# Gate and up units of a SwiGLU in pairs by a seven-product scheme

**Profiler page.** The page is one execution under the profiler, slowest core; times in us unless marked ns, Lnnn a source line. Parts: engine busy times, 40 slices in busy tenths (PEclk is TensorE's granted clock), DMA queues, the critical chain, the costliest instruction groups (busy, mean ns, idle before and its releaser), DMA issues.

```text
span 1422.4 us, 28663 instructions
## 1 busy us (share of the span) xinstructions
PE 1408.5 (99%) x11704; PEld 1383.5 (97%) x11704; DVE 780.1 (55%) x978; ACT 514.0 (36%) x779; POOL 172.3 (12%) x188
## 2 busy tenths in 40 slices
PE   8999999999999999999999999999999999999999
PEld 8999999999999999999998999999999999999999
DVE  4444444333347466576887899775554544443222
ACT  5322222222145445352143887643232222222111
POOL 1000000001100000007700110210245520000000
PEclk9999999999999999999999999999999999999999
DMA  6333333233423323228966675655368763323322
GB/s 180 90 88 90 94 96 89 83 109 105 120 76 102 89 59 89 71 77 297 310 210 211 197 187 152 195 167 167 89 176 208 212 157 88 88 87 94 96 85 82
DMA packets 271290, 187.29 MB, mean 132 GB/s; under 512 B 8081, under 2 KB 248177, under 8 KB 271105
## 3 DMA queue, kind: packets, MB, share of 16 engines
q1 hardware_dynamic: 258848, 151.56, 36.3%
q0 software_dynamic: 8928, 28.56, 7.7%
q10 hardware_dynamic: 3456, 6.39, 1.2%
HBM read 162.42 MB, written 17.77 MB: 127 GB/s over the span
## 4 chain that ended last, share of the span: by engine, by line
PE 85%; DVE 6%; ACT 3%; issue 2%; DMA 1%; SPq 1%; DVEq 0%; ACTq 0%; POOL 0%; POOLq 0%
PE ps L464 79%; PE ps L1992 2%; DVE w_lo L443 1%; DMA stage<-in_w_in 1%; DVE spl L1121 1%; PE ps L1768 1%; DMA gates_kept<-prod 1%; SPq L562 1%; PE ps L1797 1%; SPq L564 1%; PE ps L1962 1%; DVE spl_lo L1128 0%; DVE zd L1240 0%; ACT w_hi L438 0%; PE ps L1966 0%
## 5 line engine op out<-in xcount | busy, mean ns | idle before, releaser
L464 PE MATMUL ps<-xg_hi,w_hi 128*128 128x260 f32 x2512 | 512.1, 285 | 5.3 <-issue 3.9
L464 PE MATMUL ps<-xg_hi,w_lo 128*128 128x260 f32 x2512 | 506.6, 283 | 0.0
L464 PE MATMUL ps<-xg_lo,w_hi 128*128 128x260 f32 x2512 | 505.4, 283 | 0.0
L443 DVE TENSOR_TENSOR w_lo<-stage,w_hi 128x1024 fp32r<-128x1024 f32 (+1 forms) x229 | 296.6, 1295 | 250.9 <-ACT w_hi L438 246.0
L464 PEld LDWEIGHTS ps<-xg_hi,w_hi 128*128 128x128 f32 x2512 | 387.5, 189 | 13.7 <-issue 10.5
L464 PEld LDWEIGHTS ps<-xg_hi,w_lo 128*128 128x128 f32 x2512 | 387.6, 189 | 0.0
L464 PEld LDWEIGHTS ps<-xg_lo,w_hi 128*128 128x128 f32 x2512 | 387.0, 188 | 0.0
L438 ACT ACTIVATE w_hi<-stage 128x1024 fp32r<-128x1024 f32 (+1 forms) x229 | 237.2, 1037 | 308.3 <-PE ps L464 232.2
L464 PE MATMUL ps<-hid_hi,w_hi 128*128 128x260 f32 x704 | 141.9, 283 | 0.0
L464 PE MATMUL ps<-hid_hi,w_lo 128*128 128x260 f32 x704 | 141.5, 282 | 0.0
L464 PE MATMUL ps<-hid_lo,w_hi 128*128 128x260 f32 x704 | 141.3, 282 | 0.0
(11 more groups left out here) (312 smaller groups left out, 1433.5 us busy)
## 6 DMA issues: line engine op xcount, KB each, us to landing
stage<-in_w_in SPq DMA_DIRECT2D x69, 512.0 KB, 5.0
stage<-in_ffn_w_gate SPq DMA_DIRECT2D x44, 512.0 KB, 3.9
stage<-in_ffn_w_up SPq DMA_DIRECT2D x44, 512.0 KB, 3.9
stage<-in_ffn_w_down SPq DMA_DIRECT2D x32, 448.0 KB, 3.6
stage<-in_ffn_w_down SPq DMA_DIRECT2D x16, 512.0 KB, 3.9
pages<-in_cache_sb_k SPq DMA_DIRECT2D x32, 256.0 KB, 4.9
pages<-in_cache_sb_v SPq DMA_DIRECT2D x32, 256.0 KB, 3.8
gates<-gates_kept POOLq DMA_DIRECT2D x24, 260.0 KB, 4.0
```

What stands on the lines that cost most here:

```text
L443: nc.vector.tensor_tensor(low(u0)[:, 0:kt, :], stage[:, s, 0:kt, :], high(u0)[:, 0:kt, :].bitcast(F32), ALU.subtract).then_inc(unit_split, 1)
L464: mm = nc.tensor.matmul(out[:, h, :], wt[:, k, :], v[:, h * HALF:(h + 1) * HALF], start=start and k == 0 and n == 0, stop=stop and k == kt ...
```

**Old kernel.**

- time, median of 3 runs: 1422.95 us (1422.73 to 1425.06)
- profiled execution: span 1422.4 us; its own time is one of the three (1422.73, 1422.95, 1425.06 us), which one isn't recorded
- PE busy: 1408.5 us, 99%, 11704 matmuls
- DVE, ACT, POOL busy: 780.1 us (55%), 514.0 us (36%), 172.3 us (12%)
- DMA: 187.29 MB, mean 132 GB/s
- adding DMA `late_state<-late_outer`, 512 KB: 5.6 us from issue to landing
- gate weight unit, 512 KB: 3.9 us from issue to landing

**Reference program.**

```python
def rmsnorm(x, g):
    y = xf * lax.rsqrt(jnp.mean(xf * xf, axis=-1, keepdims=True) + EPS)
    return (y * g.astype(jnp.float32)).astype(x.dtype)

def swiglu(x, w_gate, w_up, w_down):      # 1024 x 2816, 1024 x 2816, 2816 x 1024
    return (jax.nn.silu(x @ w_gate) * (x @ w_up)) @ w_down

x = x + 1/2 * swiglu(rmsnorm(x, ffn1_norm), ...)
x = x + mix_layer(rmsnorm(x, mix_norm), ...)
x = x + 1/2 * swiglu(rmsnorm(x, ffn2_norm), ...)
...
# in the mixing layer, for the sampled tokens
h = h * da[..., None, None] + jnp.einsum("bgep,bgn->bgepn", xd, b_t)
```

**Patch.** The first two hidden tiles of each SwiGLU (four units) stay as they were. The other 40 units become 20 pairs, each pair two neighbouring column tiles of gate or of up. A pair is a 2 x 2 block product: column tile by row tiles (even and odd ones) by token halves. Seven products of 4 row tiles each replace eight (the form with `S1` to `S4` and `T1` to `T4`). Of the four weight sums, two are adding DMAs from SBUF to SBUF issued by GpSimd, two are GpSimd operations; all are made in place in the landed weights, once the quarter that they overwrite has been split. The moving operands are the normalised tokens and four combinations of them, made and split once at the start of each stage. Products accumulate in PSUM; ScalarE keeps copies of three intermediate sums, and VectorE adds them. `x` gives its place to staging and is loaded again before the down stage. The loops over units are unrolled. The sampled states now start when all hidden tiles of the second SwiGLU are ready.

```diff
+PAIRS = FT - 2
+PRODUCTS = 7 * PAIRS
+SETS = 3
+QUART = DT // 2
+OPERANDS = {1: 0, 2: 1, 3: 2, 5: 3, 6: 4, 7: 5, 4: 6}
+def place(pair, m):
+    late = 0 if pair == PAIRS - 1 else 2
+    return {1: max(7 * pair - 2, 0), 2: max(7 * pair - 1, 1), 6: 7 * pair + 2, 7: 7 * pair + 3, 5: 7 * pair + 4,
+            3: 7 * pair + 5 + late, 4: 7 * pair + 6 + late}[m]
+PRODUCT = {place(pair, m): (pair, m) for pair in range(PAIRS) for m in range(1, 8)}
...
+                first = PRODUCTS * (n - 1)
+                for pair in range(PAIRS):
+                    src = (wg, wu)[pair % 2].rearrange("p (j e) m -> p e j m", e=2)
+                    col, r = P * (2 + pair // 2 * 2), pair % SETS
+                    if pair < 2:
+                        sp.wait_ge(unit_split, STAGES + u_a + 2 * pair + 2)
+                    elif pair == 2:
+                        sp.wait_ge(xn_made.sem, xn_made.at((DT + 1) * n - 1))
+                        if n == 2:
+                            sp.wait_ge(x_saved, 2 * 16 * DT)
+                    else:
+                        sp.wait_ge(product_split.sem, product_split.at(first + place(pair - SETS, 4) + 1))
+                    for odd in range(2):
+                        sp.dma_start(raw_half(u_a, pair, odd), src[:, odd, :, col:col + 2 * P]
+                                     ).then_inc(raw_landed[r], 16)
+                    sp.dma_start(raw_third(pair), src[:, 0, :, col + P:col + 2 * P]).then_inc(raw_landed[r], 16)
+                sp.wait_ge(product_split.sem, product_split.at(first + place(PAIRS - 3, 4) + 1))
+                for k in range(DT):
+                    sp.dma_start(x[:, k, :], (ins["x_t"] if n == 1 else x_kept)[:, k, :]).then_inc(x_again, 16)
+                for j in range(4):
+                    sp.wait_ge(product_split.sem, product_split.at(first + place(PAIRS - 2 + j // 2, 4) + 1))
+                    k0, kt = DOWN_K[j % 3]
+                    load_unit(u_b + j, 0, wd[:, k0:k0 + kt, j // 3 * P:j // 3 * P + P], kt)
...
+            def high_product(n, u_a, k):
+                (pair, m), r = PRODUCT[k], PRODUCT[k][0] % SETS
+                if m in (1, 2, 4):
+                    act.wait_ge(raw_landed[r], 16 + 48 * loads_of(n, pair))
+                elif m in (5, 7):
+                    act.wait_ge(sums_added[r], 32 * loads_of(n, pair))
+                else:
+                    act.wait_ge(sums_made.sem, sums_made.at(2 * (PAIRS * (n - 1) + pair) + (1 if m == 6 else 2)))
+                if k < 4:
+                    act.wait_ge(unit_done, SPLITS + u_a + 2 + k // 2 + 1)
+                else:
+                    act.wait_ge(product_done.sem, product_done.at(PRODUCTS * (n - 1) + k - 3))
+                nc.scalar.activation(product_weights(u_a, k)[0], quarter(u_a, pair, m), ACT.Copy
+                                     ).then_inc(product_hi.sem, 1)
...
+                def keep_p6(pair):
+                    done(pair, 6)
+                    if pair >= 2:
+                        act.wait_ge(c21_taken.sem, c21_taken.at(before + pair - 1))
+                    nc.scalar.activation(p6_keep(pair), ps[:, product_bank(pair, 0), 0:HALF], ACT.Copy).then_inc(p6_kept.sem, 1)
...
+                    if pair % 2 == 0 and m == 3:
+                        silu_c12(pair)
+                    if old_pair % 2 == 0 and old_m == 2:
+                        silu_c11(old_pair)
+                    if old_pair % 2 == 0 and old_m == 4:
+                        silu_row2(old_pair)
+                    if old_pair % 2 and old_m in (3, 4):
+                        high_row(old_pair, old_m - 3)
...
+            def low_product(n, u_a, k):
+                hi, lo = product_weights(u_a, k)
+                dve.wait_ge(product_hi.sem, product_hi.at(PRODUCTS * (n - 1) + k + 1))
+                nc.vector.tensor_tensor(lo, quarter(u_a, *PRODUCT[k]), hi.bitcast(F32), ALU.subtract
+                                        ).then_inc(product_split.sem, 1)
...
+            def normed(n, c):
+                nc.vector.scalar_tensor_tensor(xn[:, c, :], x[:, c, :], norms[:, 2 * (n - 1), c:c + 1], rstd[:, :],
+                                               ALU.mult, ALU.mult).then_inc(xn_made.sem, 1)
...
+                    if j < 2:
+                        for c in range(QUART * j, QUART * j + QUART):
+                            normed(n, c)
+                    elif j == 2:
+                        low_operand(n, 1)
+                        low_operand(n, 2)
+                        low_product(n, u_a, 0)
+                        low_product(n, u_a, 1)
+                        dve.wait_ge(xn_made.sem, xn_made.at((DT + 1) * n - 1))
+                        nc.vector.tensor_tensor(operand_made(7), b_part(1, 1), b_part(0, 1), ALU.subtract
+                                                ).then_inc(xn_made.sem, 1)
+                low_operand(n, 3)
+                low_operand(n, 5)
+                low_operand(n, 6)
+                low_product(n, u_a, 2)
+                low_operand(n, 7)
+                low_operand(n, 4)
...
+                    if m == 2:
+                        take_c11(pair)
+                    elif m == 4:
+                        take_c21(pair)
+                    if m == 3 and pair % 2:
+                        times_c12(pair)
+                    if last_m == 5 and last_pair < PAIRS - 1:
+                        take_c22(last_pair)
+                    elif m == 5 and pair == PAIRS - 1:
+                        take_c22(pair)
+                    if k + 3 < PRODUCTS:
+                        low_product(n, u_a, k + 3)
+                    elif k == PRODUCTS - 2:
+                        rest_unit(u_b, 0, DOWN_K[0][1])
+                    if m == 2 and pair % 2:
+                        times_c11(pair)
+                    elif m == 4 and pair % 2:
+                        times_row2(pair)
+                    if old_pair % 2 and old_m in (3, 4):
+                        low_row(old_pair, old_m - 3)
...
+            def weight_sums(n, u_a):
+                def add_pair(pair):
+                    r, loads = pair % SETS, loads_of(n, pair)
+                    pool.wait_ge(raw_landed[r], 16 + 48 * loads)
+                    pool.dma_start(quarter(u_a, pair, 5), quarter(u_a, pair, 4), accum_op=ALU.add
+                                   ).then_inc(sums_added[r], 16)
+                    pool.dma_start(quarter(u_a, pair, 7), quarter(u_a, pair, 1), accum_op=ALU.add
+                                   ).then_inc(sums_added[r], 16)
+
+                def make_s2(pair):
+                    r, loads = pair % SETS, loads_of(n, pair)
+                    pool.wait_ge(sums_added[r], 32 * loads)
+                    pool.wait_ge(product_split.sem, product_split.at(PRODUCTS * (n - 1) + place(pair, 1) + 1))
+                    nc.gpsimd.tensor_tensor(quarter(u_a, pair, 6), quarter(u_a, pair, 1), quarter(u_a, pair, 5), ALU.add
+                                            ).then_inc(sums_made.sem, 1)
+
+                def make_s4(pair):
+                    pool.wait_ge(sums_made.sem, sums_made.at(2 * (PAIRS * (n - 1) + pair) + 1))
+                    pool.wait_ge(product_split.sem, product_split.at(PRODUCTS * (n - 1) + place(pair, 2) + 1))
+                    nc.gpsimd.tensor_tensor(quarter(u_a, pair, 3), quarter(u_a, pair, 2), quarter(u_a, pair, 6), ALU.add
+                                            ).then_inc(sums_made.sem, 1)
+                add_pair(0)
+                pool.wait_ge(xn_made.sem, xn_made.at((DT + 1) * n - 1))
+                nc.gpsimd.tensor_tensor(operand_made(5), b_part(0, 0), b_part(0, 1), ALU.subtract).then_inc(combs_made.sem, 1)
+                pool.wait_ge(combs_made.sem, combs_made.at(3 * (n - 1) + 1))
+                nc.gpsimd.tensor_tensor(operand_made(6), operand_made(5), b_part(1, 1), ALU.add).then_inc(combs_made.sem, 1)
+                add_pair(1)
+                make_s2(0)
+                pool.wait_ge(combs_made.sem, combs_made.at(3 * (n - 1) + 2))
+                nc.gpsimd.tensor_tensor(operand_made(4), operand_made(6), b_part(1, 0), ALU.subtract
+                                        ).then_inc(combs_made.sem, 1)
+                make_s4(0)
+                add_pair(2)
+                for pair in range(1, PAIRS):
+                    make_s2(pair)
+                    make_s4(pair)
+                    if pair + 2 < PAIRS:
+                        add_pair(pair + 2)
...
-            wait_output(pool, O_MERGE_A + DT - 1)
+            weight_sums(2, U_FFN2A)
+            pool.wait_ge(hid_ready, 2 * FT)
...
+                def multiply_product(k):
+                    pair, m = PRODUCT[k]
+                    out = ps[:, product_bank(pair, {2: 1, 7: 2, 4: 2}.get(m, 0)), 0:HALF]
+                    hi_w, lo_w = product_weights(u_a, k)
+                    hi, lo = operand(m)
+                    pe.wait_ge(product_split.sem, product_split.at(first + k + 1))
+                    if pair == 0:
```

(188 more changed lines are left out.)

152 lines of the change are left out of this document (130 added, 22 removed).

**Effect.** Run time went up by 1.7%.

The changed kernel took 1448.09 us (median of 4 runs, 1445.64 to 1450.64) beside 1423.78 us for the kernel before on the same chip: ratio 1.0171, 95% interval 1.0159 to 1.0184. It is 24 us slower; 1396 us was forecast.

A forecast was written before the change was run, and what follows sets the result against it. The prediction took TensorE to bound the two gate/up stages, busy for all 220.00 us of the window. Its sum: 1422.95 - 57.9 (matmuls) + 24 (starts) + 3 (hand-over) + 4 (stalls) = 1396 us, range 1378 to 1419.

The forecast's parts named there:

- 480 matmuls less, 57.9 us on the path that sets the end: Gate/up stages: 40 pairs at 84 matmuls in place of 96, each 0.1206 us, save 57.9 us of TensorE time.
- The steady pace should hold: Pairs of both gate/up stages: the other engines keep up with TensorE, with 4 us of stalls allowed in both stages together.
- 12 us of idle start per stage: Start of each gate/up stage: TensorE idles while tokens, combinations and split operands are made, 24 us in all.
- 3 us for the hand-over to the down units: From each gate/up stage to its down units: about 1.5 us more each, 3 us in all.
- The sampled states fit behind the second stage: After the second gate/up stage: their 120 us should just fit in 127 us of down units plus the output store.
- The other side: Gate/up pairs: weight chain too slow, every pair waits 1.5 us, 60 us in all, about 1452 us; slower had chance 0.09.

**Why the prediction was wrong.**

The main cause of the 24 us: GpSimd's arithmetic holds up VectorE's passes with two operands in SBUF. The two weight sums that GpSimd makes for each pair cost 44 us: without them the kernel took 1404.13 us in place of 1448.09, and TensorE was busy for the whole of a 140 us window. Made but read by nobody they still cost 32 us, so most of it isn't the wait for their result. Made at another place in GpSimd's order they cost the same (1446.57 us). Made by VectorE itself, the busier engine, the kernel took 1416.62 us. With GpSimd's sums a split of VectorE (the subtraction that makes the low part of a weight) is stretched from 0.69 us to as much as 3.9 us; in the same window without sums it never exceeded 0.694 us. GpSimd loses little: its second sum of a pair took 1.62 us right behind a held split and 1.28 to 1.30 us elsewhere.

The Trainium skill has the rule, in "SBUF — State Buffer", section "SBUF: two separate sides": a VectorE operation with two SBUF inputs and a GpSimd operation that reads SBUF contend for one pair of ports, as an exclusive lock and not a share of bandwidth, and whichever starts first has it for the whole instruction. The trace agrees that one excludes the other: between 100 and 240 us each of 20 held splits ended 0.54 to 0.56 us after a sum of GpSimd ended, and beside the sums of both stages no pass with an operand in PSUM took over 0.43 us. It doesn't bear out the order: a split that began at 190.88 us, and alone takes 0.69 us, was held by a sum whose record begins at 191.61 us (GpSimd's spans are rough).

The trace before already had the mark of it, beside the sampled states:

```profile
1052.66 1.38 POOL L1686 TENSOR_TENSOR late_state<-late_state,blocks 128x512 f32<-128x512 f32 x1
1053.06 2.06 DVE L443 TENSOR_TENSOR w_lo<-stage,w_hi 128x1024 fp32r<-128x1024 f32 x1
```

This split takes 1.23 us by itself. GpSimd's pass of 1.90 us began at 1054.11 us while it was still running, and others of the same kind took 1.04 us.

- **480 matmuls less, 57.9 us on the path that sets the end: right.** They are gone from the count, and the pace per matmul is unchanged: 0.1199 us in the same 140 us window before the change and in the changed kernel without sums.
- **"The steady pace should hold", with 4 us of stalls: the step that failed.** Each engine's load was added up for itself (VectorE 14 us and ScalarE 12 us of 20.3 us for two pairs) as if GpSimd worked beside them for nothing. The loads were about right: without sums VectorE was busy 99.95 of 140 us, which is 14.5 of 20.3. The loss in the steady part was 45 us in place of 4, and TensorE lost nothing in a 140 us window of it once the sums were left out (the kernel took 44 us less, some 7 of them at the starts). GpSimd's pass of 1.90 us was read as the end of a range of cost and not as the mark of a collision. What each hold-up does next stays partly open. Of 30 us that TensorE waited in the steady parts, 29 ended with a pass of VectorE. VectorE was busy for 111 of 140 us, so it is rather late in order than out of time, but no run separates the two.
- **12 us of idle start per stage: right in kind, too small.** The two starts lost 22.4 and 14.4 us, 37 us together in place of 24. Two things were missed. GpSimd's operand combinations held VectorE there as well: two passes took 4.64 us in place of 2.39, and one 6.27 us in place of 1.23; with all arithmetic off GpSimd the kernel came to 1411.35 us, 5 us below the one with only the sums moved. And after 8.7 us without a matmul the granted clock was 0.50 (1.2 GHz) from 46 to 50 us, and full again from 66 us on: 24 matmuls took 5.4 us from 46.3 us on, where full clock takes 2.9.
- **3 us for the hand-over to the down units: too large, and without weight.** TensorE stood idle 0.6 us between 270 and 290 us.
- **The sampled states fit behind the second stage: right.** Their last store was issued at 1435.8 us of 1445.6, and the down stage kept its 130 us.
- **The other side**, the weight chain falling behind by 1.5 us a pair (60 us, 1452 us in all), had about the right size (45 us over 40 pairs is 1.1 us) and the wrong reason. With no product waiting for a sum the kernel still took 1435.98 us, and with the same sums in the chain but made by VectorE 1416.62 us. That its total came within 4 us of the measured one was luck: it had too much for the steady part (60 for 45 us) and too little for the starts (24 for 37 us).

**What to carry to other kernels.**

Work moved to an idle GpSimd isn't free when VectorE's passes read two SBUF operands beside it: the cost shows as some instances at two to six times their median (1.2 to 3.9 us here), while the median stays put, so look at the longest, and at a mean that leaves the median (1.07 us against 0.69 over the run). Before an operation is given to GpSimd, price it on VectorE: here 0.69 us of VectorE's own time replaced a sum of 1.3 us on GpSimd that held VectorE for up to 3.2 us. And a scheme that saves products pays for preparing its operands once per stage: the two starts here cost 37 us of the 58 saved, and without any weight sum the kernel still won only 20 us.

**What the runs showed that was not expected.**

Issuing adding DMAs (about 1.3 and 1.8 us each on GpSimd) did not by itself stretch VectorE's splits: 0.691 to 0.694 us between 100 and 240 us in the kernel without sums. But every split that was held for over 3 us met a sum that stood right behind the issuing, and was held from before that sum's record on; beside the other sums splits took 1.2 to 1.8 us. Whether sums kept apart from the issuing would have cost less, no run shows. The adding DMAs themselves, two of 256 KB per pair beside 1.25 MB of loads, held the steady pace at 184 GB/s and a DMA share of 0.90.
